# Fourteen conditioning chunks of a two-block fp32 transformer, moved from the attentions into two gate/up stages and summed on VectorE

## The diff under test

The output projection of layer 0 carries 16 chunks and that of layer 1 carries 4. Five of the other fourteen are loaded in the second half of layer 0's second gate/up stage, nine in the second half of layer 1's first one. For these, VectorE multiplies the eight 128x256 pieces of a chunk by a column of the conditioning vector and adds them up in `row_sum`: 16 instructions for the four chunks that need both vectors, 8 for the ten that need one, each waiting for the one before it on the same row. TensorE then sums over the partitions: two matmuls for each row, with 128x128 of `row_sum` as the stationary operand and one column of ones as the moving one. These stages are unrolled, where they were loops.

```diff
-INNER = {"w_out": (1, 8), "w_out_0": (2, 24), "w_out_1": (2, 10), "w_gu": (2, 1), "w_gu1_0": (2, 1), "w_in_0": (2, 1),
+INNER = {"w_out": (1, 8), "w_out_0": (2, 16), "w_out_1": (2, 4), "w_gu": (2, 1), "w_gu1_0": (2, 1), "w_in_0": (2, 1),
...
-            add_gu(f"w_gu1_{l}", T2, half, range(4) if l == 0 and half == 0 else ())
+            add_gu(f"w_gu1_{l}", T2, half, range(4) if l == 0 and half == 0 else range(2, FH) if l and half else ())
...
-            add_gu(f"w_gu2_{l}", t, half)
+            add_gu(f"w_gu2_{l}", t, half, range(2, FH, 2) if l == 0 and half else ())
...
+    def dve_rows(dve, pr, k):
+
+        a, (turn, slot) = pr.ada(k), pr.loaded(k, 0, 1)
+        dve.wait_ge(landed[slot], 16 * (turn + 1))
+        wait(dve, row_folded, SUMMED.index(a))
+        n = rows_before(a)
+        w_t = raw[slot][:].rearrange("p (k f) -> p k f", f=2 * P)
+        for i in range(KT):
+            for w in range(rows_of(a)):
+                c = silu_c[:, i, w:w + 1]
+                if i == 0:
+                    ins = nc.vector.tensor_scalar(row_sum[:, w, :], w_t[:, i, :], c, None, ALU.mult)
+                else:
+                    dve.wait_ge(row_step, n + 1 - rows_of(a))
+                    ins = nc.vector.scalar_tensor_tensor(row_sum[:, w, :], w_t[:, i, :], c, row_sum[:, w, :], ALU.mult,
+                                                         ALU.add)
+                ins.then_inc(row_step, 1)
+                n += 1
+
+    def fold_rows(pe, pr, k):
+
+        for j in rows_due(pr, k):
+            a = pr.ada(j)
+            pe.wait_ge(row_step, rows_before(a + 1))
+            pe.wait_ge(ada_drained, a)
+            for m in range(2):
+                for w in range(rows_of(a)):
+                    last = nc.tensor.matmul(ps[6][:, 2 * m + w:2 * m + w + 1], row_sum[:, w, m * P:(m + 1) * P],
+                                            con("ones")[:, 0:1], start=m == 0 and w == 0, stop=True,
+                                            skip_group_check=True)
+            last.then_inc(row_folded, 1)
...
-            if first + k in pr.ada_at:
+            if pr.summed:
+                fold_rows(pe, pr, first + k)
+            elif first + k in pr.ada_at:
...
+            if pr.summed and rows is not None and head + k + 2 in pr.ada_at:
+                rows(pr, head + k + 2)
             evac(c, slot, head + k + RING * r)
+            if pr.summed and rows is not None:
+                rows_end(pr, head + k)
...
-                dve_mods(dve, step, x, (0, 1))
+                dve_mods(dve, step, *x)
```

More of the change, by code:

```diff
@@ L220, in __init__ @@
         self.ada0, self.ada_at = ada, ada_at
+        self.summed = bool(ada_at) and name in ("w_gu2_0", "w_gu1_1")
         self.inner = inner
@@ L296, in plan, with rows_of, rows_before, multiplied @@
     return out
+SUMMED = [pr.ada(k) for pr in plan() if pr.summed for k in pr.ada_at]
+ONE_ROW = ADA + 5 * KT // 2
+def rows_of(a):
+    return 1 if a >= ONE_ROW else 2
+def rows_before(a):
+    return KT * sum(rows_of(b) for b in SUMMED if b < a)
+def multiplied(a):
+    return a - sum(b < a for b in SUMMED)
 def load_order(products):
@@ L423, in program @@
     ada_mult = sem("ada_mult")
+    row_step = sem("row_step")
+    row_folded = sem("row_folded")
     ada_drained = sem("ada_drained")
@@ L553, in drain_ada @@
     def drain_ada(dve, a, n, b, turn=None):
-        dve.wait_ge(ada_mult, a + n)
+        dve.wait_ge(ada_mult, multiplied(a + n))
         turned[0] += 1
@@ L597, in stream_drain, with rows_due, dve_rows_end @@
         drain_ada(dve, a, 1, ps[6][:, 0:64], flat(mx[:])[:, 0:64])
+    def rows_due(pr, k):
+        return [j for j in pr.ada_at if j - 2 + rows_of(pr.ada(j)) == k]
+    def dve_rows(dve, pr, k):
[26 more added lines that the diff above has]
+            last.then_inc(row_folded, 1)
+    def dve_rows_end(dve, pr, k):
+        for j in rows_due(pr, k):
+            a = pr.ada(j)
+            dve.wait_ge(row_folded, SUMMED.index(a) + 1)
+            n = rows_of(a)
+            nc.vector.scalar_tensor_tensor(mod_tiles[:, 2 * a:2 * a + 2, 0:n],
+                                           ps[6][:, 0:4].rearrange("p (m w) -> p m w", m=2)[:, :, 0:n], float(D),
+                                           vecs[:, VAT["b_ada"][0] + 2 * a:VAT["b_ada"][0] + 2 * a + 2].unsqueeze(2)
+                                           .to_broadcast([P, 2, n]), ALU.mult, ALU.add).then_inc(ada_drained, 1)
     def inner_ada(pe, l, a):
@@ L794, in two_behind, with staged @@
         return pr.base + i + 2, at.loaded(q), (pr.base + i + 2) % RING, at.size
-    def staged(eng, pr, split, evac, chained, evac_ada=None, hi=False):
+    def staged(eng, pr, split, evac, chained, evac_ada=None, hi=False, rows=None, rows_end=None):
         head = 0
@@ L820, in body @@
         def body(c, slot, k, r):
-            if head + k in pr.ada_at and evac_ada is not None:
+            if head + k in pr.ada_at and evac_ada is not None and not pr.summed:
                 evac_ada(pr.ada(head + k))
@@ L826, in body @@
                 split(c + 2, pr.ahead.loaded(0), (slot + 2) % RING, pr.ahead.size)
+            if pr.summed and rows is not None and head + k + 2 in pr.ada_at:
+                rows(pr, head + k + 2)
             evac(c, slot, head + k + RING * r)
+            if pr.summed and rows is not None:
+                rows_end(pr, head + k)
         chunk_loop(eng, pr.base + head, pr.n - 1 - head, body, unroll=bool(pr.ada_at) or leads(pr.squares) or context_ahead(pr, 0) or pr.kind == "proj1")
         c = pr.end - 1
-        if pr.n - 1 in pr.ada_at and evac_ada is not None:
+        if pr.n - 1 in pr.ada_at and evac_ada is not None and not pr.summed:
             evac_ada(pr.ada(pr.n - 1))
@@ L838, in staged @@
         evac(c, c % RING, pr.n - 1)
+        if pr.summed and rows is not None:
+            rows_end(pr, pr.n - 1)
     def staged_whole(eng, pr, body):
@@ L1110, in dve_product @@
         else:
-            staged(dve, pr, split, evac, chained[pr.base], lambda a: stream_drain(dve, a))
+            staged(dve, pr, split, evac, chained[pr.base], lambda a: stream_drain(dve, a),
+                   rows=lambda x, k: dve_rows(dve, x, k), rows_end=lambda x, k: dve_rows_end(dve, x, k))
     squared = {pr.squares: pr for pr in products if pr.squares is not None}
@@ L1556, in program @@
     sin1 = place("sin1", [P, S], F32)
+    row_sum = place("row_sum", [P, 2, 2 * P], F32, at_rope)
     at_pos = cursor[0]
@@ L3008, in with_mods @@
     def with_mods(steps, l):
-        at = 2 if l == 0 else 1
+        at = 2 if l[0] == 0 else 1
         return steps[:-at] + [("mods", l)] + steps[-at:]
-    flow += take(1) + [("norm", "ffn")] + with_mods(take_ffn(), 0)
+    flow += take(1) + [("norm", "ffn")] + with_mods(take_ffn(), (0, (0, 1)))
     for l in range(LAYERS):
-        flow += [("norm", f"{l}.0")] + take_ffn() + [("norm", f"{l}.1")] + take(1)
+        flow += [("norm", f"{l}.0")] + (with_mods(take_ffn(), (l, (1,))) if l else take_ffn())
+        flow += [("norm", f"{l}.1")] + take(1)
         flow += [("attend", l)]
         flow += take(1) + [("norm", f"{l}.2")]
-        flow += with_mods(take_ffn(), l + 1) if l + 1 < LAYERS else take_ffn()
+        flow += with_mods(take_ffn(), (l + 1, (0,))) if l + 1 < LAYERS else take_ffn()
     flow += [("norm", "final2")]
@@ L3038, in _ @@
         lifts = {pr.base: lifted(key) + 1 for key, pr in feeds.items() if "." in key}
-        freed_by = [[(ada_mult, ada + 1)] if ada >= 0 else [(lo_ready, c + 1)] + [(lift_mult, lifts.get(c))] * (c in lifts)
+        freed_by = [[(row_step, rows_before(ada + 1))] if ada in SUMMED else [(ada_mult, multiplied(ada + 1))] if ada >= 0 else [(lo_ready, c + 1)] + [(lift_mult, lifts.get(c))] * (c in lifts)
                     for c, ada in load_order(products)]
@@ L3150, in _ @@
         step(last)
+        nc.vector.memset(mod_tiles[:, 2 * ONE_ROW:, :], 0.0)
         nc.vector.memset(silu_c[:], 0.0).then_inc(silu_c_cleared, 1)
@@ L3178, in _ @@
             elif kind == "mods":
-                dve_mods(dve, step, x, (0, 1))
-                if x == 0:
+                dve_mods(dve, step, *x)
+                if x[0] == 0:
                     copy_shift(dve, "0.0")
```

## The program it belongs to

```python
for l in range(DEPTH_2):
    last = l == DEPTH_2 - 1
    mod_x = (jax.nn.silu(c) @ w_ada[l] + b_ada[l]).reshape(bn, 1, N_MOD, d)
    mod_c = (jax.nn.silu(c_ctx) @ w_ada[l] + b_ada[l]).reshape(1, 1, N_MOD, d)
    h_x = _half_ffn(h_x, norm_g[l, 0], mod_x[:, :, 0], mod_x[:, :, 1], mod_x[:, :, 2], ffn1_up[l], ffn1_down[l])
    h_c = _half_ffn(h_c, norm_g[l, 0], mod_c[:, :, 0], mod_c[:, :, 1], mod_c[:, :, 2], ffn1_up[l], ffn1_down[l])
    a_x = _modulate(_rmsnorm(h_x, norm_g[l, 1]), mod_x[:, :, 3], mod_x[:, :, 4])
    a_c = _modulate(_rmsnorm(h_c, norm_g[l, 1]), mod_c[:, :, 3], mod_c[:, :, 4])
    ...
    h_x = h_x + mod_x[:, :, 5] * (jnp.concatenate([o_a, o_b, o_c], axis=-1) @ w_out[l])
    h_x = _half_ffn(h_x, norm_g[l, 2], mod_x[:, :, 6], mod_x[:, :, 7], mod_x[:, :, 8], ffn2_up[l], ffn2_down[l])
    if not last:
        ...
        h_c = h_c + mod_c[:, :, 5] * (jnp.concatenate([oa_c, ob_c, oc_c], axis=-1) @ w_out[l])
        h_c = _half_ffn(h_c, norm_g[l, 2], mod_c[:, :, 6], mod_c[:, :, 7], mod_c[:, :, 8], ffn2_up[l], ffn2_down[l])
```

## The kernel as it stood

| | before |
|---|---|
| median of three runs | 2136.4 us |
| profiled execution, its span | 2136.53 us, 2135.2 us |
| TensorE busy | 2090.3 us (98%) |
| VectorE busy | 1133.3 us (53%) |
| ScalarE busy | 803.4 us (38%) |
| conditioning chunks loaded | 72 of 1024 KB, median 5.6 us from issue to landing |

### One profiled run, no edit

How to read it: one execution, slowest core, us unless ns; L and a number is a source line. 1 busy time by engine, 2 the same in 40 slices (tenths; PEclk the granted TensorE clock), 3 DMA queues, 4 the chain that set the end, 5 groups by cost and what they waited for, 6 DMA issues and landing times.

```text
span 2135.2 us, 37791 instructions
## 1 busy us (share of the span) xinstructions
PE 2090.3 (98%) x16142; PEld 1790.2 (84%) x16142; DVE 1133.3 (53%) x1781; ACT 803.4 (38%) x1171; POOL 53.9 (3%) x58
## 2 busy tenths in 40 slices
PE   7999999999999999999999999999999999999998
PEld 6987899998888888866888888888888888879998
DVE  5666765765333346675553333464333346767665
ACT  5343553553222234255432222343222224355443
POOL 0000200000000000400000000000000000200000
PEclk9999999999999999999999999999999999999999
DMA  7536755453233225259322322232232225355543
GB/s 294 218 128 219 266 182 194 160 185 139 104 106 115 85 77 127 96 185 323 125 79 80 107 99 92 82 132 99 74 113 99 86 82 160 118 207 176 181 173 112
DMA packets 66852, 303.24 MB, mean 142 GB/s; under 512 B 13728, under 2 KB 17184, under 8 KB 44960
## 3 DMA queue, kind: packets, MB, share of 16 engines
q1 hardware_dynamic: 66720, 301.34, 40.9%
HBM read 300.26 MB, written 1.05 MB: 141 GB/s over the span
## 4 chain that ended last, share of the span: by engine, by line
PE 88%; DVE 7%; ACT 2%; DMA 2%; issue 1%; SPq 0%; ACTq 0%; DVEq 0%
PE ps L489 25%; PE ps L490 25%; PE ps L491 25%; PE ps L521 2%; DVE w_lo L476 2%; PE ps L2155 1%; DMA raw<-in_w_ada 1%; DVE a_lo L1442 1%; PE ps L2444 1%; PE ps L2432 1%; PE ps L2404 1%; DVE mx L2537 1%; ACT a_hi L1342 1%; PE ps L533 1%; DVE nrm L1455 1%
## 5 line engine op out<-in xcount | busy, mean ns | idle before, releaser
L489 PE MATMUL ps<-a_hi,w_hi 128*128 128x512 f32 (+2 forms) x2120 | 725.6, 342 | 4.2 <-DVE w_lo L476 3.9
L490 PE MATMUL ps<-a_lo,w_hi 128*128 128x512 f32 (+2 forms) x2120 | 721.6, 340 | 0.0
L491 PE MATMUL ps<-a_hi,w_lo 128*128 128x512 f32 (+2 forms) x2120 | 721.4, 340 | 0.0
L476 DVE TENSOR_TENSOR w_lo<-raw,w_hi 128x2048 fp32r<-128x2048 f32 (+2 forms) x231 | 472.1, 2046 | 131.6 <-ACT w_hi L470 131.1
L470 ACT ACTIVATE w_hi<-raw 128x2048 fp32r<-128x2048 f32 (+2 forms) x229 | 391.5, 1715 | 198.6 <-PE ps L491 167.1
L489 PEld LDWEIGHTS ps<-a_hi,w_hi 128*128 128x128 f32 x2120 | 402.0, 190 | 53.1 <-DVE w_lo L476 4.2
L491 PEld LDWEIGHTS ps<-a_hi,w_lo 128*128 128x128 f32 x2120 | 402.2, 190 | 45.0
L490 PEld LDWEIGHTS ps<-a_lo,w_hi 128*128 128x128 f32 x2120 | 402.2, 190 | 44.1
L489 PE MATMUL ps<-ff_hi,w_hi 128*128 128x512 f32 (+1 forms) x880 | 306.0, 348 | 0.6 <-DVE ff_lo L999 0.3
L490 PE MATMUL ps<-ff_lo,w_hi 128*128 128x512 f32 (+1 forms) x880 | 305.0, 347 | 0.0
L491 PE MATMUL ps<-ff_hi,w_lo 128*128 128x512 f32 (+1 forms) x880 | 305.0, 347 | 0.0
(11 more groups left out here) (430 smaller groups left out, 1945.5 us busy)
## 6 DMA issues: line engine op xcount, KB each, us to landing
raw<-in_w_gu SPq DMA_DIRECT2D x110, 1024.0 KB, 4.8
raw<-in_w_ada SPq DMA_DIRECT2D x72, 1024.0 KB, 5.6
raw<-in_w_dn SPq DMA_DIRECT2D x80, 704.0 KB, 4.1
raw<-in_w_in SPq DMA_DIRECT2D x26, 1024.0 KB, 6.5
raw<-in_w_out SPq DMA_DIRECT2D x12, 1024.0 KB, 5.1
direct<-in_w_cmp SPq DMA_DIRECT2D x4, 1024.0 KB, 8.2
h<-in_x SPq DMA_DIRECT2D x2, 1024.0 KB, 7.1
nb<-in_rpb SPq DMA_DIRECT2D x32, 64.0 KB, 7.3
```

Of the source, the lines that this page charges most:

```text
L476: nc.vector.tensor_tensor(w_lo[slot][:, cols], raw[b][:, cols], w_hi[slot][:, cols].bitcast(F32), ALU.subtract).then_inc(lo_ready if done ...
L489: nc.tensor.matmul(banks[m], w1, a1, start=start and k == 0, stop=False)
L490: nc.tensor.matmul(banks[m], w1, a2, start=False, stop=False)
L491: last = nc.tensor.matmul(banks[m], w2, a1, start=False, stop=stop and k == pr.kt - 1)
```

## Forecast, written ahead of the run

TensorE was taken to set the pace in both places the change touches. About 23.5 us gained in the attentions, less about 10.7 us of folds, gave about 13 us net: 2123.5 us, range 2114 to 2131.

## Timing with the edit

The kernel now needs 1.9% more time.

The changed kernel took 2178.12 us (median of four runs, 2176.35 to 2182.35) against 2137.59 us before on the same chip. The ratio is 1.0194, 95% interval 1.018 to 1.0208: 40 us slower, where some 13 us faster was forecast. The profiled execution took 2177.19 us.

A forecast was written before the change was run, and what follows sets the result against it.

The forecast's parts named there:

- a bubble of 0.1 us: Folds in the two gate/up stages: some 0.1 us of bubble on TensorE at each of fourteen folds.
- 10.7: Added TensorE time for all fourteen folds: 72 fp32 records at 9.3 us plus bubbles, about 10.7 us.
- The rival named in the prediction: Gate/up chunks: VectorE's row sums delay low parts or evacuation, TensorE waits some 3 us in each of fourteen; 2166 us, chance 0.04 slower.
- off the path, as forecast: Row sums in gate/up stages: 144 VectorE instructions near 0.41 us plus waits, at most some 8 us beside a chunk, off the path.
- the 16 us that I set beside them: Gate/up chunk taken as 16 us long, with two thirds of VectorE's time free for the row sums.
- 23.5 us from the attentions: Gain from removing chunks in both attentions: 20 us in layer 0, 3 to 4 in layer 1, together about 23.5 us.
- 16.4 for two waits for loads: Near the end of layer 0's attention: two TensorE waits for chunk loads, 8.40 and 7.99 us, both go.
- 4 for the other cost of eight chunks in layer 0: Layer 0's attention: of 8.1 us of matmuls in the last eight chunks, 4 us come back, ScalarE and VectorE limiting.
- 3 to 4 for six chunks in layer 1: Layer 1's attention: six chunks go, some four or five in the chain at 1.01 us each; 3 to 4 us back.

## Review

### Why the prediction was wrong

**The main cause of the loss.** A fold, the two or four matmuls by which TensorE sums a chunk's `row_sum` over the partitions, waits until VectorE has taken the result columns of the fold before out of their bank, and VectorE does that only after it has finished the gate/up chunk beside it. With folds at consecutive gate/up chunks, TensorE stands still from the end of one chunk, through ScalarE's and VectorE's steps on that chunk (0.61 + 0.70 + 0.64 + 0.69 us in the chain), until the columns are out: nine times in the two stages, 2.96 us each (the wait list of the whole kernel has 26.7 us for it). With VectorE taking the columns before it finishes the gate/up chunk, and all else as in the change, the kernel took 2139.58 us instead of 2178.12. The Trainium skill, page "Perfetto Trace Analysis", section "Matmuls", advises that independent matmul groups rotate through PSUM banks so that the evacuation of one overlaps the next group's matmuls. The folds here all use the same four columns of one bank; that other columns would do as well as the exchange of VectorE's two steps was not tried.

**The clock added to it.** After six of these nine gaps TensorE's clock fell from 2.4 to 1.2 GHz: matmuls of 0.23 us took 0.43 us for about 3 us (5 us after one gap), in the nine-chunk stage the granted clock was 0.92, and five of its chunks grew by 5.3 to 6.5 us where three grew by 3.7 to 3.8. That is 1.6 us more in four chunks and 2.8 in one, some 9 of the stage's 39 us. With the columns taken first, and so the gaps gone, the clock was 1.00 there.

**The step that failed: the folds' wait was priced at a bubble of 0.1 us.** I took the folds as TensorE work alone (9.3 us and a small bubble each), and the only thing that I saw a fold wait for was the row sums. They were ready. The second wait in the fold, for the previous chunk's columns, I did not place: its setter stands behind the chunk's evacuation in VectorE's order, and that evacuation starts when the multiplication ends, which is just when the next fold is due. The price of the matmuls was near: 0.94 us for a chunk of two rows, 0.5 us for a chunk of one, and 8.7 us in the two stages where no fold had a wait, against 10.7.

**The rival named in the prediction came nearer to the time, with the wrong cause.** It forecast 2166 us and put the loss on VectorE's row sums, 3 us in each of fourteen chunks; that waits of 3 us were then found elsewhere is chance. With 126 of the 144 row instructions left out the kernel still took 2182.73 us. The row sums were off the path, as forecast, though each took 0.48 us and not 0.41, and though a gate/up chunk lasts 10.9 us in these stages (98 us for nine in the kernel before) and not the 16 us that I set beside them:

```profile
L639 DVE SCALAR_TENSOR_TENSOR row_sum<-raw,silu_c,row_sum x126: 475/484/488, 1240.6 to 1736.9; 128x256 f32<-128x256 f32 x126
```

(Changed kernel, instructions that write `row_sum`: nanoseconds least, median, most.)

**The gain was also overestimated threefold.** I forecast 23.5 us from the attentions: 16.4 for two waits for loads, 4 for the other cost of eight chunks in layer 0, 3 to 4 for six chunks in layer 1. In the changed kernel's trace the attentions and what lies behind them gave 8.0 us. With the folds and seven eighths of the row sums left out as well, and the chunks still loaded in the later stages, the kernel took 2133.28 us against 2138.08, 2 to 8 us less by the runs and 9.2 by the trace, which is that of its fastest run.

- The wrong reading was that of the two loads. Their 8.40 and 7.99 us in the chain of waits were counted as 16.4 us of idle time. TensorE was idle for 0.97 and 2.20 us of them; the rest it spent on other chunks and jobs. With the last eight loads cut to a sixteenth the kernel took 2136.05 us, no difference from 2138.08 beyond the interval (3 us less to 1 us more), and the attention was 3.3 us shorter in the trace. A piece of the chain is the time that a load took, and TensorE's other work ran beside it. (The two loads were those of the sixth chunk from the end and of the last, not both among the last four.)
- The 4 us for the matmuls of eight chunks were about right while the clock stayed up: layer 0's attention was 3.3 us shorter with the small loads and 6.9 us without the chunks, so their matmuls gave 3.6 us. In the changed kernel the attention was only 5.7 us shorter, which leaves 2.4 us for them; there the granted clock had fallen to 0.91 in its last 20 us, where it was 1.00 in the kernel without folds. Each figure is read from one trace.
- Layer 1's six chunks gave 1.9 us where 3 to 4 were forecast. The same 1.9 us stands in the traces of all four kernels that leave them out.

A chunk was not worth the same everywhere. In the middle of layer 0's attention the jobs hardly went faster without the chunks: ScalarE's exponentials of every second job wait for VectorE in both kernels. Timeline of ScalarE in the kernel before, then in the changed one:

```profile
990.39 0.56 ACT L2485 ACTIVATE ee<-ps,nm,rn 128x256 f32<-128x256 f32 x1 [1.78 <-DVE nm L2539]
...
996.20 0.56 ACT L2485 ACTIVATE ee<-ps,nm,rn 128x256 f32<-128x256 f32 x1 [1.79 <-DVE nm L2539]
```

```profile
990.50 0.56 ACT L2564 ACTIVATE ee<-ps,nm,rn 128x256 f32<-128x256 f32 x1 [1.79 <-DVE nm L2618]
...
995.96 0.56 ACT L2564 ACTIVATE ee<-ps,nm,rn 128x256 f32<-128x256 f32 x1 [1.79 <-DVE nm L2618]
```

Two jobs took 5.81 us with their two chunks and 5.46 us without, 0.17 us a job where a chunk takes 1.01. These chunks stood in time that TensorE would otherwise spend waiting for ScalarE and VectorE. Busy time that fills gaps is not pace. Over the last jobs it was otherwise. Timeline of ScalarE's last step of a pair of jobs, from the fourth pair from the end to the last, first in the kernel with loads of a sixteenth, which still multiplies all chunks, then in the one without chunks and folds:

```profile
1001.00 0.40 ACT L2519 ACTIVATE a_hi<-ps 128x256 fp32r<-128x256 f32 x1
...
1012.12 0.39 ACT L2519 ACTIVATE a_hi<-ps 128x256 fp32r<-128x256 f32 x1 [1.48 <-PE ps L2444]
```

```profile
998.97 0.42 ACT L2591 ACTIVATE a_hi<-ps 128x256 fp32r<-128x256 f32 x1
...
1007.20 0.38 ACT L2591 ACTIVATE a_hi<-ps 128x256 fp32r<-128x256 f32 x1 [0.48 <-PE ps L2516]
```

This end took 11.12 us with its last four chunks and 8.23 without, 0.7 us a chunk, so most of the 3.6 us came from here.

**The balance.** Removed: 5.7, 1.9 and 0.4 us. Added: 8.7 us of folds, as measured where they had no wait, and 39.5 us of waits and lowered clock; the sum is the 40.2 us between the traces. Even with the waits gone by the exchange, the folds on a full TensorE cost what the attentions gave: 2139.58 against 2138.08 us, no difference beyond the interval.

### What to carry to other kernels

For each new wait on the engine that sets the pace, find the instruction that signals it and read what stands ahead of that instruction in its own engine's order; a free engine signals late if the signal queues behind work that waits for the pacing engine itself. Before a piece of the chain of waits is counted as gain, look at the idle time of the engine in front of the instruction that it released; the Trainium skill says the same of gaps (page "Perfetto Trace Analysis", section "Optimization Strategy": find the gaps between slices on the engine and what each waits for), and this trace agrees: 3.2 us of gaps against 16.4 us of chain. Work that fills the gaps of a stage whose pace other engines set is cheap there (0.17 us a job for matmuls of 1.01 us, in the middle of layer 0's attention), and moving it to a stage where its engine is full must be paid in full. At the end of such a stage the same work can cost more (0.7 us of the 1.01 here), so price it job by job.

### What the runs showed of the hardware

A gap of about 3 us on TensorE, repeated once per chunk of 11 us of matmuls in the nine-chunk stage, was enough to bring the granted clock to half after some of the gaps and not after others: 3.66 us was lost at one chunk and 5.28 us at the next, at the same gap of 2.96 us. The Trainium skill's page "TensorE: Matmul & The Clock Gate", section "Part 1: The HAM clock gate", says that the clock follows how busy TensorE has been recently; the matmuls of 0.43 us behind the gaps, and the clock of 1.00 in the same stage without them, agree. A wait that the list gives with 2.96 us therefore cost up to 6 us.

The clock also fell near the end of layer 0's attention once its last chunks were gone, in the changed kernel and the two others with folds (0.91 from 988 to 1008 us in each), but not in the kernel without folds, whose instructions are the same there. The busy time by stretch, first the changed kernel, then the other:

```profile
988.00:1008.00 20.00, 16.25 (x152) 9.83 (x151) 12.24 (x41) 13.36 (x48) 0.00 (x0) 0.91 0.27 105
```

```profile
988.00:1008.00 20.00, 15.96 (x160) 10.01 (x161) 12.94 (x43) 13.87 (x48) 0.00 (x0) 1.00 0.28 108
```

The attention was 5.7 us shorter in the first and 6.9 in the second. Why the clock fell in one and not in the other no run shows.
